# Gather of the next pair of rounds into four PSUM banks, its second half moved into the down projection

**Trace summary.** The page is one execution under the profiler, slowest core; times in us unless marked ns, Lnnn a source line. Parts: engine busy times, 40 slices in busy tenths (PEclk is TensorE's granted clock), DMA queues, the critical chain, the costliest instruction groups (busy, mean ns, idle before and its releaser), DMA issues.

```text
span 1471.1 us, 21330 instructions
## 1 busy us (share of the span) xinstructions
PE 1431.3 (97%) x7906; PEld 1234.5 (84%) x7906; DVE 1163.5 (79%) x1018; ACT 935.7 (64%) x817; POOL 18.4 (1%) x42
## 2 busy tenths in 40 slices
PE   8999999999999999998999999899999989999997
PEld 7899999999898888887888888788888878888886
DVE  7676555667667889887888988688898868888886
ACT  5554333335557777775777777577777757777775
POOL 3000000000010000000000000000000000000000
PEclk9999999999999999999999999999999999999999
DMA  9335544444317999998699999879999987999992
GB/s 363 127 115 176 191 178 173 172 172 144 115 59 272 377 359 364 348 368 341 257 377 361 357 350 374 326 272 366 365 352 360 372 314 287 360 370 358 349 381 96
DMA packets 59796, 419.92 MB, mean 285 GB/s; under 512 B 7216, under 2 KB 7216, under 8 KB 9264
## 3 DMA queue, kind: packets, MB, share of 16 engines
q1 hardware_dynamic: 59696, 418.54, 75.6%
HBM read 417.46 MB, written 1.05 MB: 284 GB/s over the span
## 4 chain that ended last, share of the span: by engine, by line
PE 91%; DVE 3%; ACT 2%; issue 2%; DMA 0%; SPq 0%; DVEq 0%; ACTq 0%
PE bank L466 28%; PE bank L468 28%; PE bank L467 28%; PE bank L860 2%; PE bank L792 1%; ACT w_hi L923 1%; DVE w_lo L1232 1%; PE bank L645 1%; PE bank L628 0%; DMA h_t<-x_t 0%; PE bank L617 0%; PE bank L810 0%; PE bank L811 0%; DVE xn_lo L1238 0%; ACT xg_hi L1132 0%
## 5 line engine op out<-in xcount | busy, mean ns | idle before, releaser
L1232 DVE TENSOR_TENSOR w_lo<-raw,w_hi 128x2048 fp32r<-128x2048 f32 x394 | 896.3, 2288 | 210.9 <-ACT w_hi L923 210.0
L923 ACT ACTIVATE w_hi<-raw 128x2048 fp32r<-128x2048 f32 x394 | 753.7, 1916 | 191.7 <-PE bank L468 190.3
L466 PE MATMUL bank<-w_hi,xg_hi 128*128 128x512 f32 x896 | 354.3, 395 | 1.2 <-DVE w_lo L1232 0.9
L468 PE MATMUL bank<-w_hi,xg_lo 128*128 128x512 f32 x896 | 349.5, 390 | 0.0
L467 PE MATMUL bank<-w_lo,xg_hi 128*128 128x512 f32 x896 | 349.0, 390 | 0.0
L468 PEld LDWEIGHTS bank<-w_hi,xg_lo 128*128 128x128 f32 x896 | 168.2, 188 | 35.7
L466 PEld LDWEIGHTS bank<-w_hi,xg_hi 128*128 128x128 f32 x896 | 168.3, 188 | 35.3 <-DVE w_lo L1232 1.3
L467 PEld LDWEIGHTS bank<-w_lo,xg_hi 128*128 128x128 f32 x896 | 168.4, 188 | 33.6
L466 PE MATMUL bank<-xn_hi,w_hi 128*128 128x272 f32 (+1 forms) x608 | 179.3, 295 | 2.6 <-DVE w_lo L1416 2.2
L466 PE MATMUL bank<-w_hi,ht_hi 128*128 128x512 f32 x448 | 179.5, 401 | 0.0
L468 PE MATMUL bank<-w_hi,ht_lo 128*128 128x512 f32 x448 | 177.6, 396 | 0.0
(11 more groups left out here) (191 smaller groups left out, 1257.5 us busy)
## 6 DMA issues: line engine op xcount, KB each, us to landing
raw<-w_moe SPq DMA_DIRECT2D x336, 1024.0 KB, 7.0
raw<-w_ffn SPq DMA_DIRECT2D x42, 1024.0 KB, 4.8
raw<-w_mix SPq DMA_DIRECT2D x16, 1024.0 KB, 5.0
h_t<-x_t SPq DMA_DIRECT2D x4, 272.0 KB, 4.5
raw<-w_mix SPq DMA_DIRECT2D x4, 256.0 KB, 5.6
raw<-w_mix SPq DMA_DIRECT2D x2, 512.0 KB, 8.3
out<-n_tok SPq DMA_DIRECT2D x4, 256.0 KB, 2.1
pw<-pool_w SPq DMA_DIRECT2D x1, 512.0 KB, 9.9
```

What stands on the lines that cost most here:

```text
L466: pe.matmul(o, a_hi, b_hi, start=start, stop=False)
L468: return pe.matmul(o, a_lo, b_hi, start=False, stop=stop)
L923: act.activation(w_hi[:, g % SPLIT, :], raw[:, g % RAW, :], ACT.Copy).then_inc(hi_ready, 1)
L1232: dve.tensor_tensor(w_lo[:, g % SPLIT, :], raw[:, g % RAW, :], w_hi[:, g % SPLIT, :].bitcast(F32), ALU.subtract).then_inc(lo_ready, 1)
```

**Starting point.**

- time, median of 3 runs: 1471.69 us (1470.82 to 1472.78)
- the profiled execution: 1473.21 us, its span 1471.1 us
- TensorE matmul busy: 1431.3 us (97%)
- VectorE busy: 1163.5 us (79%)
- ScalarE busy: 935.7 us (64%)
- chain that ended last: PE 91%, DVE 3%, ACT 2%, issue 2%
- read from HBM: 417.46 MB, 284 GB/s over the span

**Reference program.**

```python
def moe_swiglu(x, w_router, w_gate, w_up, w_down):
    logits = (x @ w_router).astype(jnp.float32)
    top_vals, top_idx = lax.top_k(logits, TOP_K)          # TOP_K = 2 of 8 experts
    gates = jax.nn.softmax(top_vals, axis=-1)
    gate_full = jnp.sum(jax.nn.one_hot(top_idx, N_EXPERTS, dtype=jnp.float32) * gates[..., None], axis=1)
    y = jnp.zeros_like(x)
    for e in range(N_EXPERTS):
        y = y + gate_full[:, e:e + 1] * swiglu(x, w_gate[e], w_up[e], w_down[e])
    return y
# x: 256 tokens x 1024 after RMSNorm; w_gate, w_up 1024 x 3584, w_down 3584 x 1024 per expert
```

**Patch.** The four parts of a gather get a bank each (5, 6, 7 and 1), so the wait for `xg_lo` inside the gather goes. Parts 2 and 3 are gathered between the two down blocks of step 5 (38 and 39), right behind the last transposition of hidden values, and not ahead of block 40. The slots' norms move from ahead of the gather, in bank 7, to behind its second half, in bank 0. ScalarE evicts parts 0 and 1 one split earlier in its order (with block 38 of the loop, not 39), parts 2 and 3 two positions earlier (39, not 41). VectorE evicts them at 38 and 39, not at 40 and 41. For the first pair, ahead of the loop, the norms come between the halves of the gather.

```diff
+GATHER_BANK = (5, 6, 7, 1)
...
                 for part in parts:
-                    b = 5 + part % 2
-                    if part >= 2:
-                        pe.wait_ge(xg_lo_ready, KT * pair + 2 * (part - 1))
+                    b = GATHER_BANK[part]
...
-            def slot_norms():
+            def slot_norms(b):
...
-                        m = pe.matmul(bank[:, 7, SEQ + 2 + h:SEQ + 3 + h],
+                        m = pe.matmul(bank[:, b, h:h + 1],
...
             gather(0, (0, 1))
+            pe.wait_ge(tok_rstd_ready, 1)
+            slot_norms(FILL[2])
             pe.wait_ge(x_lo_ready, 2 * NT)
             gather(0, (2, 3))
-            pe.wait_ge(tok_rstd_ready, 1)
-            slot_norms()
...
                         if n == STEPS - 2 and a == 0:
                             turn_hidden(r, STEPS - 1)
+                            if h:
+                                gather_next((2, 3))
...
                         if 0 in parts:
                             pe.wait_ge(pick_ready, 2 * NT * i + 4 * NT)
-                            slot_norms()
                         gather(i + 1, parts)
+                        if 0 not in parts:
+                            pe.wait_ge(e_silu_ready, 1 + STEPS * (2 * i + 2))
+                            slot_norms(0)
...
                         pe.wait_ge(e_silu_ready, 1 + STEPS * r + n)
+                        if n == 0 and h == 0:
+                            pe.wait_ge(slot_rstd_ready, i + 1)
...
-                    if h:
-                        gather_next((2, 3))
-                    expert_down(r, STEPS - 1)
+                    expert_down(r, h, STEPS - 1)
...
-                    if h and j == FFN_G - 3:
+                    if h and j == FFN_G - 4:
                         with act.If(i < end - 1):
                             act.wait_ge(weights_done, MOE + e_gate(STEPS - 1) + 4 + FFN_G * r)
                             gathered_high(i + 1, 0)
                             gathered_high(i + 1, 1)
-                            act.wait_ge(e_h_ready, 1 + STEPS * (r + 1))
-                            slot_norms(i + 1)
...
-                    if h and j == FFN_G - 1:
+                    if h and j == FFN_G - 3:
                         with act.If(i < end - 1):
                             gathered_high(i + 1, 2)
                             gathered_high(i + 1, 3)
+                            act.wait_ge(e_h_ready, 1 + STEPS * (r + 1))
+                            slot_norms(i + 1, 0)
...
-                    if h and j in (FFN_G - 2, FFN_G - 1):
+                    if h and j in (FFN_G - 4, FFN_G - 3):
                         with dve.If(i < end - 1):
-                            gathered_rest(i + 1, 0 if j == FFN_G - 2 else 2)
-                            gathered_rest(i + 1, 1 if j == FFN_G - 2 else 3)
+                            gathered_rest(i + 1, 0 if j == FFN_G - 4 else 2)
+                            gathered_rest(i + 1, 1 if j == FFN_G - 4 else 3)
```

More of the change, by code:

```diff
@@ L837, in hidden_half, with expert_down @@
                     m.then_inc(weights_done, 1)
-                def expert_down(r, n):
+                def expert_down(r, h, n):
                     pe.wait_ge(ht_lo_ready, STEPS * r + n + 1)
@@ L905, in _ @@
                                 gather_next((0, 1))
-                            expert_down(r, n - 1)
+                            expert_down(r, h, n - 1)
                             if n < STEPS - 1:
                                 turn_hidden(r, n)
-                    if h:
-                        gather_next((2, 3))
-                    expert_down(r, STEPS - 1)
+                    expert_down(r, h, STEPS - 1)
             keep_clock(0, 4)
@@ L1123, in _ @@
                 input_high(1, t)
-            for t in range(NT):
                 keep_input(1, t)
@@ L1131, in gathered_high, with slot_norms @@
                 for k in range(2):
-                    act.activation(xg_hi[:, 2 * part + k, :], bank[:, 5 + part % 2, 2 * P * k:2 * P * (k + 1)],
+                    act.activation(xg_hi[:, 2 * part + k, :], bank[:, GATHER_BANK[part], 2 * P * k:2 * P * (k + 1)],
                                    ACT.Copy, scale=gain[:, 3, 2 * part + k:2 * part + k + 1]).then_inc(xg_hi_ready, 1)
-            def slot_norms(pair):
+            def slot_norms(pair, b):
                 act.wait_ge(norms_psum, pair + 1)
[L1137 to L1141, removed]
+                act.activation(slot_rstd[:], bank[:, b, 0:2], ACT.Copy).then_inc(slot_rstd_ready, 1)
+            gathered_high(0, 0)
+            gathered_high(0, 1)
+            slot_norms(0, FILL[2])
+            gathered_high(0, 2)
+            gathered_high(0, 3)
             act.nop().then_inc(e_silu_ready, 1)
@@ L1554, in gathered_rest @@
                     kk = 2 * part + k
-                    dve.scalar_tensor_tensor(xg_lo[:, kk, :], bank[:, 5 + part % 2, 2 * P * k:2 * P * (k + 1)],
+                    dve.scalar_tensor_tensor(xg_lo[:, kk, :], bank[:, GATHER_BANK[part], 2 * P * k:2 * P * (k + 1)],
                                              gain[:, 3, kk:kk + 1], xg_hi[:, kk, :].bitcast(F32), ALU.mult,
```

**Outcome.** The edit saved 0.91% of the run time.

The changed kernel takes 1458.96 us, the median of 5 runs (1454.27 to 1462.44); the kernel before took 1471.69 us beside it (1470.82 to 1474.27). The ratio is 0.9909, with a 95% interval of 0.9886 to 0.9932. That is faster by 12.7 us, about half of the 23.5 us forecast (1471.69 - 1448.2), and the time lies outside the stated range of 1445.5 to 1452.5 us. The runs of the changed kernel also lie further apart: 8.2 us against 3.5.

A forecast was written before the change was run, and what follows sets the result against it. TensorE was taken to set the pace in the expert loop; removing 7.9 us at each of three boundaries, 23.7 us, with 0.5 us allowed for small waits and perhaps a few tenths gained ahead, gave 1448.2 us, range 1445.5 to 1452.5 us.

The forecast's parts named there:

- The removed stall: At each pair boundary in the loop: 6.1 us wait plus 1.6 and 0.2 us after it, 7.9 us; 23.7 us for three.
- what may come back: In the loop: evictions of 1.65 us ahead of the splits of blocks 41 and 42; 0.5 us in all for small waits.
- The gain of "a few tenths" ahead of the loop: In the first gather, ahead of the loop: it may gain a few tenths of a us.
- The strongest rival: In the loop: without stalls TensorE waits for weights, giving back 23.7 us, ending at about 1475 us; chance of slower 0.02.

**Why the prediction missed.**

**The removed stall was read rightly.** The forecast was 1448.2 us, 23.5 us less than before. It took away 6.1 us of TensorE's standing still in each of three pair boundaries and 1.8 us of slow matmuls behind it, 7.9 us together. In the changed kernel no matmul of the gather inside the loop waits any more, and its second half takes 2.0 us (685.51 to 687.48 us), like the first, where it took 3.6 us. With one load kept away from the branches (below) and the old order ahead of the loop, a pair took 248.1 us against 256.1 us before: 8.0 us less, where 7.9 us were forecast. That kernel took 1447.05 us, against 1472.19 us for the kernel before measured beside it.

**The step that failed was what may come back.** The forecast gave back 0.5 us in all, for splits of weights that come late, and put the DMA traffic that the stall had held off at nothing unless TensorE ran out of weights. The main cause of the missing half is that TensorE's branch back to the loop's start fetches instructions by DMA, and that the removed stall had been keeping the DMA engines idle at just that moment. Before, the splits of weights had rested while TensorE did, no buffer came free, the DMA share over the 4 us from the branch was 0.02, and the branch took 3.4 us, hidden behind the 4.1 us of matmuls in TensorE's queue. After the change the splits run on, a 1 MB load is issued 0.6 us ahead of the branch, the DMA share is 0.76, and the branch takes 6.0 us: a new wait of 2.31, 2.10 and 2.21 us at the start of three pairs, 6.6 us in all. Two runs show it. With that one load held until TensorE had finished the pair, the branches came back to 3.3 to 3.6 us and the waits at the loop's start were gone. With the load moved onto the branch in the kernel before, and no instruction of TensorE, ScalarE or VectorE changed, the branches grew to 5.3 to 6.4 us, TensorE stood still for 1.7, 2.5 and 1.4 us, and the time rose from 1471.34 to 1479.84 us.

The Trainium skill (Runtime: NRT & Kernel Launch, section Instruction fetch mechanics) says that instructions come in 16 KiB blocks over the sequencer's own DMA queue, and that a taken branch to a page outside the current window of two must wait for a DMA fetch. TensorE's trace agrees: a 16 KB packet stands behind each branch back, the branch ends 1.35 to 1.50 us after it, and it takes 3.3 us or more where the one not taken takes 76 ns.

**The clock.** In the kernel before, the stall of 6.1 us also cost clock: over the second half of the gather behind it, the granted clock of TensorE was 0.50 (1.2 GHz; the first number behind POOL's busy time in the row), and this is why its matmuls were slow.

```profile
694.20:697.60 3.40, 3.40 (x16) 3.40 (x17) 0.72 (x2) 0.00 (x0) 0.00 (x0) 0.50 0.86 316
```

A wait of 2.2 us can be followed by matmuls at half clock too. Behind the third one, which ended at 1199.77 us, the granted clock was 0.5 for 3.4 us from 1200.5 us on, and the last pair with what follows it took 256.8 us where it took 255.3 before: 1.6 us before rounding. Behind the first two it stayed at full (2.4 GHz). With the waits gone, no stretch at half clock was left between 450 us and the loop's end, and the four times lay within 1.6 us (1445.80 to 1447.41), against 8.2 us for five of the changed kernel. The mean granted clock of these five goes with their times: 0.996 in the run of 1454.27 us, 0.993 to 0.994 in those of 1458.68 to 1459.48, 0.992 in that of 1462.44. So the clock fell for longer in some runs than in others; behind which waits is known for the profiled one alone.

**The gain of "a few tenths" ahead of the loop was a loss.** The start behind ScalarE's table loads came at 458.88 us, not 457.58. Of these 1.3 us, 0.5 are a wait for `w_lo` that grew from 0.86 to 1.35 us. It was 1.33 us in the other kernel with the new order ahead of the loop, and 0.70 to 0.86 us in the three others with the old one. The other 0.8 us came before the loop's first matmul, where two kernels that are the same up to there differ by more (449.10 and 447.26 us), so they can't be put down to the change.

**The account.** From the start behind the table loads (457.58 us) to the start of the fourth pair (1215.83 us) the kernel before took 758.25 us. The changed kernel with the load kept clear of both engines' branches took 734.16 us for it (454.37 to 1188.53 us), so 24.1 us were there to gain. Of these, the changed kernel lost 6.6 us in waits at the branch, 1.6 us by the slow clock behind one of them and 1.3 us up to the start behind the table loads. That leaves 14.6 us, and the spans of the two profiled runs differ by 1471.1 - 1456.6 = 14.5 us. The medians differ by 12.7 us, mostly as the profiled run of the kernel before was 1.5 us above its median.

**The strongest rival had the right object and the wrong victim.** It said that the stalls are rests in which the weight buffers fill, that the loads are near their limit, and that TensorE would wait for weights and gain nothing. No wait for a loaded expert block appeared in the changed kernel; the loads' traffic cost time through the instruction fetch. The small waits from late splits that were allowed for, 0.5 us in all, did not show either: with the fetches clear of the loads, TensorE never waited for a split past the loop's first microseconds, though VectorE was busy 9.47 of 10 us. The split for the first block of a pair was ready 1.1 us before TensorE could have used it, not 0.5 us.

**A row was misread, without harm.** The prediction gave VectorE 88.39 us of work in 108 us. That is the busy time of TensorE's weight loads; VectorE's, the next in the row, is 95.58 us. VectorE had 12.4 us to spare there and not 19.6, and TensorE, busy for 107.98 us, still set the pace.

**A first mend showed the same cause on another engine.** With the load held until TensorE had finished the pair, the held loads came out together at the time of ScalarE's branch back. ScalarE stood still for 3.8 to 4.2 us, as it had for 3.6 to 4.3 us in the changed kernel; now that TensorE no longer stopped at its own branch, ScalarE's late splits held it up, twice in each pair for 0.4 to 1.0 us. Holding the load for two more blocks, with the old order ahead of the loop in both kernels, took that away: from 1452.74 to 1447.05 us. Of these 5.7 us, 4.7 are the two waits in each of three pairs; the half-clock stretch ahead of the loop was also 3.4 us shorter in the profiled run.

**What to carry to other kernels.**

A stall that is taken away is also a rest taken from the DMA engines: ask what small, urgent transfer used to slip through in it, and at a loop's branch back that can be an engine's instruction fetch, here TensorE's and ScalarE's. Where a loop's body is too long to stay loaded (here TensorE fetched 11 packets of 16 KB in each pass), keep bulk loads out of the few microseconds around the branch back, by a wait that holds back one load with slack; here one such wait, with the old order ahead of the loop, took the changed kernel from 1458.96 to 1447.05 us. Where a matmul's releaser was done before the wait began and the weight load in front of it says "issue", look up the branch's own duration before believing the releaser.

**What the runs showed of the hardware that was not expected.**

- A taken branch back of TensorE's loop took 3.3 to 3.8 us with the DMA engines quiet and 5.3 to 6.4 us with one or two 1 MB loads under way; some 4.1 us of it are hidden by matmuls that are queued already. In all 18 cases it ended 1.35 to 1.50 us after its 16 KB packet ended.
- The fetch's packet started 3.8 us after the branch instead of 1.0 us, 2.8 us later. The 1 MB load in front of it stands in the records as 128 packets of 8 KB with a median of 0.31 us, 8 for each of 16 DMA engines if they are shared out evenly. By this estimate the load keeps an engine for 8 x 0.31 = 2.5 us, so the fetch waited for about its engine's whole share of the load, and not for one 8 KB packet. The Trainium skill (DMA: Bandwidth & Descriptors, section Queues, rings and completion order) says that a DMA engine takes turns between its queues packet by packet, and that such a packet is a group of descriptors, typically 9 to 17. That rule fits the 2.8 us if each 8 KB record is one descriptor; if each were a whole packet, the fetch would lose 0.3 us and the branch take about 3.7 us by this estimate, where 5.9 to 6.1 us was measured. No run here shows how the records are grouped.
- ScalarE's fetch can cost it 3.6 to 4.3 us in the same way, where it stood still for 1.2 to 1.5 us with the DMA engines quiet. The profile put these halts down to "issue" in some pairs and to TensorE in others.
- Waits of TensorE with this one cause were given to three different releasers in one trace: `w_lo`, `xg_lo` and "issue".
